# Both inner layer norms applied behind the next projection, in a one-layer decoder on eight cores

## The chip, the cores and the metric

The kernel runs on one Trainium2 chip, as one program on all 8 cores at once. The cores don't talk to each other; each computes 64 of the 512 output rows and reads all weights for itself. The metric is the device time of the slowest core in microseconds (us). TensorE (PE in the profile) multiplies, VectorE (DVE) and ScalarE (ACT) move results out of PSUM and do the element-wise work, GpSimd (POOL) helps early on, and SyncE's queue (SP) issues the weight loads.

## The reference

One decoder layer, all in float32. Three sub-layers follow each other, each with a residual and a layer norm behind it:

```
mix = concat(fox_attention, diff_attention, dilated_attention) @ w_o
x1  = layer_norm(ALPHA * x  + mix,                                ln1_g, ln1_b)
x2  = layer_norm(ALPHA * x1 + memory_cross_attention(x1, mem),    ln2_g, ln2_b)
out = layer_norm(ALPHA * x2 + conv_glu_ffn(x2),                   ln3_g, ln3_b)

layer_norm(x, g, b): (x - mean) * rsqrt(var + 1e-5) * g + b      # over the 1024 features of a row
memory_cross_attention(x, mem): q = x @ w_mq; 4 heads over 256 memory rows; (softmax(q k^T) v) @ w_mo
conv_glu_ffn(x): u = x @ w_up (1024 x 5632); causal depthwise convolution of width 3 over the rows;
                 (gelu(gate half) * value half) @ w_down (2816 x 1024)
```

Both inner norms are followed by a projection (`w_mq`, `w_up`) and feed a residual.

## The kernel before

Each core has 66 query rows (`NQ`): its 64 and 2 rows ahead of them for the convolution (`HALO`). The weights come as 130 strips of 128x1024 (512 KB) in the order of use: keys, values, queries, `wo`, `mq`, `mk`, `mv`, `mo`, then `up` and `down`. SyncE loads them in that order into a ring of slots; a load waits until its slot's last user is done (`load`).

Accuracy near float32 comes from splitting: ScalarE rounds a strip to a short format (`round_strip`, L1092, into `w_hi`), VectorE subtracts to get the rest (`split_low`, L1417, into `w_lo`), and TensorE makes three products, high by high, high by low and low by high (`project`, L716; `up`, L1015). Half of the `up` strips (quarters 0 and 2, "native") are multiplied as they are in float32 (`up_native`, L999). The split parts rotate through 8 places, so ScalarE and VectorE can be 8 strips ahead.

Every engine has its own instruction list, written out in Python in the order in which it runs; engines meet at counting semaphores alone. Around the change the order is this:

- First norm. `wo` gives 66x1024 in two PSUM banks. VectorE's `layer_norm` adds the residual into `y_rows` (L1618), takes the statistics of each half (L1620), combines them (L1622) and subtracts the mean (L1626). ScalarE's `find_rstd` makes the inverse deviation and puts it on a 66x66 diagonal (`rstd_diag`, L1225). TensorE, which ran 17 dummy products (`warm_up`, L681), multiplies each 66x128 block of `y_rows` by the diagonal, which turns it to features-by-rows and scales it at once (`turn_norm`, L837). VectorE multiplies by the weight and adds the bias (`gain_pair`, L1634) into `x1`; ScalarE rounds pairs of tiles into `in_hi` (`round_norm`, L1231), VectorE makes `in_lo` (`low_pair`, L1642).
- `mq` in two halves of its columns, 8 strips each; its result is copied to rows (`copy_queries`, L1244), turned by plain transposes (`turn_rows`, L828) and kept. `x1` is also transposed back to rows (L859) and kept as `x1_rows` for the next residual (L1662).
- Memory attention: keys are carried back onto the queries (L883, L894), softmax, memory rows weighed (`weigh_memory`, L927; `low_weighted`, L1688), `mv` (L943), then `mo`.
- Second norm: the same routines with 12 dummy products. Then the feed-forward stage: 11 groups of four `up` quarters. The result of a group is copied to rows by ScalarE (`keep_up`, L1328), turned by 4 plain transposes one group later (`turn_up`, L1026), convolved, gated, and multiplied by two `down` strips three groups later. In group 0, `x1` is also transposed back (L1063) and copied by ScalarE as the last residual (L1378); the first two `turn_up` wait for those copies, since they use the same banks.
- The tail adds that residual times ALPHA (L1798), normalizes and stores.

Of the kernel before, what the change touches and what calls it, by code (L numbers as in the profile page):

```python
# [43 lines left out]
NQ = OWN + HALO  # L44
Q0 = SEQ - NQ
# [28 lines left out]
N_COLS = COL_LAM + 4 * (HD // 2)  # L74
# [4 lines left out]
WARM_START, WARM_NORMS = 9, (17, 12)  # L79
# [15 lines left out]
NATIVE_QUARTERS = (0, 2)  # L95

# [158 lines left out]
NORM_T_BANKS = [2, 3, 0, 1]  # L255
# [18 lines left out]
def build_layer(nc, stream, x_window, x_query, mem_rows, mem_cols, params, tables, last_norm, gate_sums, out):  # L274
# [8 lines left out]
    with ctx:  # L283
# [7 lines left out]
        tab_rows = sb("tab_rows", [P, 2 * SEQ + KT * NQ])  # L291
# [19 lines left out]
        rstd_diag = sb("rstd_diag", [NQ, NQ])  # L311
        lam_s = sb("lam_s", [P, 6])
# [27 lines left out]
        in_hi = sb("in_hi", [P, KT, NQ], F32R)  # L340
        in_lo = sb("in_lo", [P, KT, NQ], F32R)
# [16 lines left out]
        x1 = tab_rows[:, 2 * SEQ:2 * SEQ + KT * NQ].rearrange("p (k q) -> p k q", k=KT)  # L358
# [12 lines left out]
        up_out = tab[:, 0:2, :]  # L371
# [7 lines left out]
        x1_rows = bias_rows[0:NQ, D:2 * D]  # L379

        x2_tok = mem_t[0:OWN, 0:4, :].rearrange("p a b -> p (a b)")
# [63 lines left out]
        ln_rows = [sem(f"ln_rows{n}") for n in range(2)]  # L445
        ln_scale = [sem(f"ln_scale{n}") for n in range(2)]
# [46 lines left out]
        res_made = sem("res_made")  # L493
# [130 lines left out]
        def _(pe):  # L624
# [79 lines left out]
            def project(kind, n, x_high, x_low, banks, halves=(0, 1), done=None, low_ready=None):  # L704
# [6 lines left out]
                for h in halves:  # L711
                    cs = slice(512 * h, 512 * (h + 1))
                    for t, (x, w) in enumerate([(x_high, hi), (x_high, lo), (x_low, hi)]):
                        if t == 2 and h == 0 and low_ready is not None:
                            pe.wait_ge(*low_ready)
                        mm = pe.matmul(ps[0:NQ, banks[h], :], x[:, n, :], w[:, cs], start=(n == 0 and t == 0),  # L716
                                       stop=(n == KT - 1 and t == 2))
# [113 lines left out]
            def turn_norm(n):  # L831

                pe.wait_ge(ln_scale[n], 1)
                for k in range(KT):
                    if k % 4 == 0:
                        pe.wait_ge(ln_rows[n], k // 4 + 1)
                    mm = pe.matmul(ps[:, NORM_T_BANKS[k // 2], (k % 2) * NQ:(k % 2 + 1) * NQ], y_rows[:, k * P:(k + 1) * P],  # L837
                                   rstd_diag[:, :], start=True, stop=True)
                    if k % 2 == 1:
                        mm.then_inc(ln_turned[n], 1)  # L840

            warm_up(WARM_NORMS[0])
            turn_norm(0)


            pe.wait_ge(scored, N_MAPS)
            for h in range(2):
                for n in range(KT):
                    if h == 0:
                        pe.wait_ge(in_hi_done[0], n // 2 + 1)  # L850
                        project("mq", n, in_hi, in_lo, MQ_BANKS, (0,), mq_half_done, (in_lo_done[0], n // 2 + 1))
                    else:
                        project("mq", n, in_hi, in_lo, MQ_BANKS, (1,))
                    if h == 1 and n == 3:
                        pe.wait_ge(mq_copied, 1)
                        turn_rows(y_rows[:, 0:512], MQ_T_BANKS[0]).then_inc(mq_turned, 1)

            for k in range(KT):
                mm = pe.transpose(ps[0:NQ, X1_BANKS[k // 4], (k % 4) * P:(k % 4 + 1) * P], x1[:, k, :], ident[:, :])  # L859
            mm.then_inc(x1_turned, 1)  # L860
            pe.wait_ge(mq_copied, 2)
            turn_rows(y_rows[:, 512:D], MQ_T_BANKS[1]).then_inc(mq_turned, 1)
# [104 lines left out]
            for n in range(4):  # L967
                memory_values(n)
                if n == 1:
                    turn_probs(1)  # L970
            for f in range(KT):
                weigh_memory(1, f)
                if f == 3:
                    turn_values(0)
            for n in range(4, KT):
                memory_values(n)
            for n in range(KT - 2):
                if n % 4 == 0:
                    pe.wait_ge(mv_hi_done, n // 4 + 1)
                project("mo", n, in_hi, in_lo, MO_BANKS, low_ready=(mv_lo_done, n // 4 + 1))  # L980
# [12 lines left out]
            def up_native(i, q):  # L993
# [3 lines left out]
                for k in (2 * q, 2 * q + 1):  # L997
                    cs = slice((k % 2) * 512, (k % 2 + 1) * 512)
                    mm = pe.matmul(ps[0:NQ, UP_BANKS[i % 2], :], x1[:, k, :], slot(u)[:, cs], start=(k == 0),  # L999
# [3 lines left out]
            def up(i, q):  # L1003
# [6 lines left out]
                for k in (2 * q, 2 * q + 1):  # L1010
                    cs = slice((k % 2) * 512, (k % 2 + 1) * 512)
                    for t, (x, w) in enumerate([(in_hi, hi), (in_hi, lo), (in_lo, hi)]):
                        if i == 0 and k == 2 * q and t == 2:
                            pe.wait_ge(in_lo_done[1], q + 1)
                        mm = pe.matmul(ps[0:NQ, UP_BANKS[i % 2], :], x[:, k, :], w[:, cs],  # L1015
# [3 lines left out]
            def turn_up(i):  # L1019
# [3 lines left out]
                if i < 2:  # L1023
                    pe.wait_ge(res_evac, i + 1)
                for j in range(4):
                    mm = pe.transpose(ps[:, UP_T_BANKS[j // 2][i % 2], j % 2 * NQ:(j % 2 + 1) * NQ], up_out[:, i % 2, j * P:(j + 1) * P],  # L1026
                                      ident[0:NQ, 0:NQ])
# [23 lines left out]
            for i in range(GROUPS):  # L1051
                for q in range(4):
                    if q == 0 and i >= 2:
                        pe.wait_ge(up_evac, i - 1)
                    if i == 0:
                        pe.wait_ge(in_hi_done[1], q + 1)
                    up(i, q)
                    if q == 1 and i >= 1:
                        turn_up(i - 1)
                if i == 0:  # L1060

                    for k in range(KT):
                        mm = pe.transpose(ps[0:OWN, RES_BANKS[k // 4], (k % 4) * P:(k % 4 + 1) * P],  # L1063
                                          x1[:, k, HALO:NQ], ident[:, :])
                    mm.then_inc(res_turned, 1)
                if i >= DOWN_LAG:
                    for j in range(2):
                        down(2 * (i - DOWN_LAG) + j).then_inc(split_used, 1)
            turn_up(GROUPS - 1)
# [8 lines left out]
        def _(act):  # L1078
# [137 lines left out]
            def find_rstd(n, rows):  # L1216
# [6 lines left out]
                chain(ins)  # L1223

# [713 lines left out]
```

## Time and profile before

| | us |
|---|---|
| time, median of 3 runs (349.77 to 350.09) | 349.82 |
| the profiled execution's own time | 349.54 |
| its span on the slowest core (core 5; the others 345.6 to 347.0) | 347.5 |
| TensorE busy in that span | 329.3 |
| VectorE busy | 220.5 |
| ScalarE busy | 186.2 |
| weights and inputs read from memory, MB | 74.29 |

The profile is one execution. Its span runs from the first to the last instruction of the slowest core; the time measured around it is about 2 us longer. TensorE's products are pipelined: a product of 512 columns is recorded with 0.39 us, but in a stream one starts every 0.23 us, so what a group of products costs is read from the distance of starts. A float32 product appears as two records, each with its own weight load (PEld); a float32 transpose as one. The granted clock is TensorE's: 1.00 is 2.4 GHz, 0.50 is 1.2 GHz.

### The profile page before, as it was taken

The numbers are of one execution on the slowest core, as the hardware profiler recorded it, in microseconds if no ns is written. First come the engines' busy times: TensorE is split into PE (matmuls) and PEld (weight loads), VectorE is DVE, ScalarE is ACT, GpSimd is POOL, SyncE is SP. The second block draws the span as 40 slices with busy tenths as digits, with TensorE's granted clock in tenths as the row PEclk, the third lists the DMA queues.
The fourth block names the chain that finished last, engine by engine and source line by source line (L and its number), as shares of the span: only waits on it lengthen the run. The fifth ranks groups of instructions, "written<-read, shape, count | busy, mean of one in ns | idle before, by whom it ended". The sixth has DMA issues, their size and how long they took to land.

```text
span 347.5 us, 4845 instructions; the slowest of 8 cores (345.6 to 347.5 us)
## 1 busy us (share of the span) xinstructions
PE 329.3 (95%) x1725; PEld 228.6 (66%) x1725; DVE 220.5 (63%) x442; ACT 186.2 (54%) x339; POOL 30.0 (9%) x23
## 2 busy tenths in 40 slices
PE   6899999999999999997999997999989999999991
PEld 5677877666777676556679997967434555555550
DVE  2741442667686376688714448646977777788876
ACT  3733413854444443757125556542886777777770
POOL 0049604250000000000000000000000000000000
PEclk9899999999999999999899999899999999999998
DMA  6999957693000323479996953999799999998001
GB/s 177 313 276 352 335 171 235 205 272 131 0 0 2 119 64 92 153 263 290 330 323 185 307 179 126 299 301 304 201 313 323 337 344 346 305 311 303 0 0 31
DMA packets 21094, 74.87 MB, mean 215 GB/s; under 512 B 2373, under 2 KB 2501, under 8 KB 20685
## 3 DMA queue, kind: packets, MB, share of 16 engines
q1 hardware_dynamic: 20618, 71.40, 63.9%
q10 hardware_dynamic: 453, 3.17, 3.3%
q8 instruction: 13, 0.21, 0.3%
q14 instruction: 10, 0.08, 0.1%
HBM read 74.29 MB, written 0.27 MB: 215 GB/s over the span
## 4 chain that ended last, share of the span: by engine, by line
PE 81%; DVE 8%; ACT 4%; issue 3%; DMA 2%; SPq 0%; DVEq 0%; ACTq 0%
PE ps L655 13%; PE ps L716 12%; PE ps L673 12%; PE ps L999 9%; PE ps L1015 8%; PE ps L883 4%; PE ps L748 4%; PE ps L782 3%; PE ps L943 2%; PE ps L927 2%; PE ps L894 2%; PE ps L1047 2%; PE ps L1041 2%; DMA x_raw<-x_window 2%; PE ps L763 2%
## 5 line engine op out<-in xcount | busy, mean ns | idle before, releaser
L1092 ACT ACTIVATE w_hi<-ring 128x1024 fp32r<-128x1024 f32 x49 | 50.8, 1053 | 34.0 <-PE ps L655 13.4
L1417 DVE TENSOR_TENSOR w_lo<-ring,w_hi 128x1024 fp32r<-128x1024 f32 x40 | 49.1, 1249 | 8.8 <-ACT w_hi L1092 8.8
L655 PE MATMUL ps<-x_hi,w_hi 128*128 128x512 f32 x64 | 27.1, 423 | 3.0 <-DVE x_lo L1435 2.9
L1169 ACT ACTIVATE prob_rows<-prob_rows,neg_max 66x512 f32<-66x512 f32 x20 | 14.4, 722 | 23.1 <-DVE neg_max L1539 23.1
L999 PE MATMUL ps<-ring,tab_rows 128*66 128x512 f32 x56 | 26.4, 593 | 0.0
L1417 DVE TENSOR_TENSOR w_lo_more<-ring,w_hi_more 128x1024 fp32r<-128x1024 f32 x16 | 19.4, 1223 | 10.4 <-ACT w_hi_more L1092 10.4
L673 PE MATMUL ps<-w_hi,x_hi 128*128 128x512 f32 x64 | 25.9, 405 | 0.0
L655 PE MATMUL ps<-x_lo,w_hi 128*128 128x512 f32 x64 | 25.6, 401 | 0.0
L655 PE MATMUL ps<-x_hi,w_lo 128*128 128x512 f32 x64 | 25.5, 398 | 0.0
L673 PE MATMUL ps<-w_lo,x_hi 128*128 128x512 f32 x64 | 25.0, 390 | 0.0
L673 PE MATMUL ps<-w_hi,x_lo 128*128 128x512 f32 x64 | 24.9, 390 | 0.0
L594 POOL TENSOR_TENSOR w_lo<-ring,w_hi 128x1024 fp32r<-128x1024 f32 x9 | 21.4, 2397 | 23.6 <-ACT w_hi L1092 23.6
L1468 DVE TENSOR_TENSOR k_lo<-ps,k_hi 128x512 fp32r<-128x512 f32 x8 | 5.5, 691 | 26.0 <-ACT k_hi L1098 26.0
L1539 DVE CUSTOM_DVE_ANT_0 prob_rows<-ps,bias_rows 66x512 f32<-66x512 f32 x20 | 13.4, 683 | 11.5 <-issue 11.1
L1337 ACT ACTIVATE bias_rows<-ps,cols 128x64 f32<-128x64 f32 x44 | 15.3, 402 | 9.6 <-PE ps L1026 9.5
L655 PEld LDWEIGHTS ps<-x_hi,w_hi 128*128 128x128 f32 x64 | 12.5, 196 | 9.7 <-DVE x_lo L1435 3.4
L1092 ACT ACTIVATE w_hi_more<-ring 128x1024 fp32r<-128x1024 f32 x16 | 16.5, 1048 | 0.0
L1417 DVE TENSOR_TENSOR w_lo_last<-ring,w_hi_last 128x1024 fp32r<-128x1024 f32 x12 | 14.5, 1219 | 1.6 <-ACT w_hi_last L1092 1.6
L673 PEld LDWEIGHTS ps<-w_hi,x_hi 128*128 128x128 f32 x64 | 12.0, 188 | 5.3 <-issue 2.9
L655 PEld LDWEIGHTS ps<-x_hi,w_lo 128*128 128x128 f32 x64 | 12.4, 194 | 2.9
L655 PEld LDWEIGHTS ps<-x_lo,w_hi 128*128 128x128 f32 x64 | 12.6, 197 | 2.4
L673 PEld LDWEIGHTS ps<-w_hi,x_lo 128*128 128x128 f32 x64 | 12.0, 188 | 2.6
(246 smaller groups left out, 742.1 us busy)
## 6 DMA issues: line engine op xcount, KB each, us to landing
ring<-stream SPq DMA_DIRECT2D x97, 512.0 KB, 11.0
extra<-stream SPq DMA_DIRECT2D x18, 512.0 KB, 10.7
forget_rows<-stream SPq DMA_DIRECT2D x7, 512.0 KB, 11.8
prob_rows<-stream SPq DMA_DIRECT2D x6, 512.0 KB, 11.0
x_raw<-x_window SPq DMA_DIRECT2D x8, 256.0 KB, 7.4
ring<-stream SPq DMA_DIRECT2D x4, 256.0 KB, 7.2
mem_t<-mem_cols ACTq DMA_DIRECT2D x1, 1024.0 KB, 11.9
mem_tok<-mem_rows ACTq DMA_DIRECT2D x1, 1024.0 KB, 15.2
```

Of the source, the lines that this page charges most:

```text
L594: pool.tensor_tensor(part(False, n), slot(u), part(True, n).bitcast(F32), ALU.subtract).then_inc(part_lo_pool, 1)
L655: mm = pe.matmul(ps[:, bank, :], w[:, rows], x[:, k, :], start=(k == 0 and t == 0), stop=(k == KT - 1 and t == 2))
L673: mm = pe.matmul(ps[:, tok, :], x[:, 2 * q + k, ts], w[:, cs], start=(q == 0 and k == 0 and t == 0), stop=(q == 3 and k == 1 and t == 2))
L716: mm = pe.matmul(ps[0:NQ, banks[h], :], x[:, n, :], w[:, cs], start=(n == 0 and t == 0), stop=(n == KT - 1 and t == 2))
L748: mm = pe.matmul(ps[0:NQ, S_BANK[m], :], q[rows, kt, :], k[rows, kt, :], start=(t == 0), stop=(t == 2))
L883: mm = pe.matmul(ps[:, MEMQ_BANKS[j % 2], h * NQ:h * NQ + WIDE], slot(u)[:, c:c + P], act_flat[:, f * NQ:f * NQ + WIDE], start=(k == 0), s ...
L999: mm = pe.matmul(ps[0:NQ, UP_BANKS[i % 2], :], x1[:, k, :], slot(u)[:, cs], start=(k == 0), stop=(k == KT - 1))
L1015: mm = pe.matmul(ps[0:NQ, UP_BANKS[i % 2], :], x[:, k, :], w[:, cs], start=(k == 0 and t == 0), stop=(k == KT - 1 and t == 2))
L1092: act.activation(part(True, n), slot(u), ACT.Copy).then_inc(part_hi, 1)
L1169: act.activation(row, row, ACT.Exp, bias=neg_max[:, m:m + 1], scale=-1.0, accum_out=den[:, m:m + 1]).then_inc(exp_done, 1)
L1337: ins = act.activation(conv[:, i % 2, j, :], ps[:, UP_T_BANKS[g][i % 2], j % 2 * NQ + HALO:(j % 2 + 1) * NQ], ACT.Identity, bias=col(COL_C ...
L1417: vec.tensor_tensor(part(False, n), slot(u), part(True, n).bitcast(F32), ALU.subtract)\
```

## The change

Both norms are no longer applied to the projection's input. With s the rows before the norm, m their mean and r their inverse deviation, the norm is r*(s*g) - r*m*g + b. So the projection multiplies s*g, and two more columns of the stationary operand, g and b themselves, give g@W and b@W as rows 66 and 67 of the same product (`NX` = 68 rows, `put_gains`). The row mix r, -r*m and 1 is a 68x66 matrix `mix`, made by one small product of `rstd_diag` with `lift` (`make_mix`, `keep_mix`), and applied where the projected rows are turned anyway: `turn_mixed` for `mq`, `turn_up` for the 11 groups. These were plain transposes against the identity and are now products with `mix`. For the residuals, `mix_res` (ALPHA times `mix`) multiplies the kept 68 rows into the banks of `mo` (`add_first_norm`) and, after group 3's `down` products, into those of `down`. The first product of either norm now needs only the sums, turned by plain transposes (`turn_sums`); the dummy products are gone. The statistics come later on every list. The up strip 0 is split ahead of the second norm instead of in it. The cast of `up_out` no longer multiplies by the validity column; that is in `mix`. The tail's multiply by ALPHA (L1798) is gone. The parameter block grows from 387 to 519 columns.

```diff
-            warm_up(WARM_NORMS[0])
-            turn_norm(0)
+            turn_sums(0, 0, (ln_rows[0], 1))
+            turn_sums(0, 1, (ln_rows[0], 2))
...
+            def turn_mixed(rows, bank, n):
+                pe.wait_ge(mix_ready, 2 * n + 1)
+                for j in range(4):
+                    mm = pe.matmul(ps[:, bank, j * NQ:(j + 1) * NQ], rows[:, j * P:(j + 1) * P], mix[:, n, :],
+                                   start=True, stop=True)
+                return mm
+            def make_mix(n):
+                pe.wait_ge(ln_scale[n], 1)
+                pe.wait_ge(ln_lifted, n + 1)
+                pe.matmul(ps[0:NX, MIX_BANKS[n], 0:NQ], lift[:, :], rstd_diag[:, :], start=True, stop=True)\
+                    .then_inc(ln_mixed, 1)
...
+                    if h == 1 and n == 2:
+                        make_mix(0)
+                    if h == 1 and n == 4:
                         pe.wait_ge(mq_copied, 1)
-                        turn_rows(y_rows[:, 0:512], MQ_T_BANKS[0]).then_inc(mq_turned, 1)
+                        turn_mixed(mq_rows[:, 0:512], MQ_T_BANKS[0], 0).then_inc(mq_turned, 1)
...
+            def add_first_norm(h):
+                pe.matmul(ps[0:NQ, MO_BANKS[h], :], mix_res[:, 0, :], x1_rows[:, 512 * h:512 * (h + 1)], start=True,
+                          stop=False)
+            add_first_norm(0)
             for f in range(KT):
                 weigh_memory(1, f)
...
+            add_first_norm(1)
...
-            for n in (KT - 2, KT - 1):
-                project("mo", n, in_hi, in_lo, MO_BANKS, (1,))
-            warm_up(WARM_NORMS[1])
-            turn_norm(1)
+            project("mo", KT - 2, in_hi, in_lo, MO_BANKS, (1,))
+            turn_sums(1, 0, (ln_rows[1], 1))
+            project("mo", KT - 1, in_hi, in_lo, MO_BANKS, (1,))
...
                 for j in range(4):
-                    mm = pe.transpose(ps[:, UP_T_BANKS[j // 2][i % 2], ...], up_out[:, i % 2, ...], ident[0:NQ, 0:NQ])
+                    mm = pe.matmul(ps[:, UP_T_BANKS[j // 2][i % 2], ...], up_out[:, i % 2, ...], mix[:, 1, :], ...)
...
                     up(i, q)
+                    if i == 0 and q == 0:
+                        turn_sums(1, 1, (ln_rows_act, 1))
...
+                if i == DOWN_LAG:
+                    for h in range(2):
+                        pe.matmul(ps[0:OWN, DOWN_BANKS[h], :], mix_res[:, 1, HALO:NQ],
+                                  x2_rows[:, 512 * h:512 * (h + 1)], start=False, stop=False, ...)
...
             round_strip(FIRST_UP)
+            act.activation(y_rows[:, 512:D], ps[0:NQ, MO_BANKS[1], :], ACT.Copy).then_inc(ln_rows_act, 1)
+            round_pair(1, 1)
+            round_strip(FIRST_UP + 1)
+            round_pair(1, 3)
+            round_strip(FIRST_UP + 2)
             find_rstd(1, NQ)
-            round_strip(FIRST_UP + 1)
-            round_norm(1)
-            for n in range(FIRST_UP + 2, FIRST_UP + LATE_PARTS):
+            for n in range(FIRST_UP + 3, FIRST_UP + LATE_PARTS):
                 round_strip(n)
...
-                vec.scalar_tensor_tensor(x2_tok[:, cs], x2_tok[:, cs], ALPHA, down_low[:, cs], ALU.mult, ALU.add)\
-                   .then_inc(res_made, 1)
```

VectorE's list at the first norm, before: `w_lo_last` and `w_lo` are splits of `mq` strips, `bias_rows` holds `y_rows`, `tab_rows` holds `x1`, `den` the statistics.

```order
L1417 TENSOR_TENSOR w_lo_last<-ring,w_hi_last 128x1024
L1618 SCALAR_TENSOR_TENSOR bias_rows<-xq_tok,ps 66x512
L1620 BN_STATS den<-bias_rows 66x6
L1618 SCALAR_TENSOR_TENSOR bias_rows<-xq_tok,ps 66x512
L1620 BN_STATS den<-bias_rows 66x6
L1622 BN_AGGR den<-den 66x2
L1626 TENSOR_SCALAR bias_rows<-bias_rows,den 66x512 x2
L1417 TENSOR_TENSOR w_lo_last<-ring,w_hi_last 128x1024
L1634 TENSOR_SCALAR tab_rows<-ps,cols 128x66 x4
L1642 TENSOR_TENSOR in_lo<-tab_rows,in_hi 128x132
```

The same place in the changed kernel, from the first gain pair (now L1695) to the split of the eighth `mq` strip; ahead of these rows stand the two L1713 that make the sums.

```order
L1695 TENSOR_SCALAR tab_rows<-ps,cols 128x66 x4
L1703 TENSOR_TENSOR in_lo<-tab_rows,in_hi 128x2x66
L1695 TENSOR_SCALAR tab_rows<-ps,cols 128x66 x2
L1703 TENSOR_TENSOR in_lo<-tab_rows,in_hi 128x2x66
L1695 TENSOR_SCALAR tab_rows<-ps,cols 128x66 x2
L1703 TENSOR_TENSOR in_lo<-tab_rows,in_hi 128x2x66 x2
L1471 TENSOR_TENSOR w_lo_last<-ring,w_hi_last 128x1024
L1471 TENSOR_TENSOR w_lo<-ring,w_hi 128x1024
L1667 BN_STATS den<-bias_rows 66x6 x2
L1669 BN_AGGR den<-den 66x2
L1671 TENSOR_SCALAR lift<-den 66x1
L1471 TENSOR_TENSOR w_lo<-ring,w_hi 128x1024
```

The statistics have moved from ahead of the gain pairs to between the splits of the sixth and seventh `mq` strips (`w_lo_last`, `w_lo`) and that of the eighth, the last row.

ScalarE's list at the second norm, before, from the inverse deviation to the loading of the table for the GELU; `w_hi...` rows are strips of `up`, `in_hi` rows the projection's input:

```order
L1218 ACTIVATE den<-den,eps 66x1
L1219 ACTIVATE den<-den 66x1
L1225 ACTIVATE rstd_diag<-ident,den 66x66
L1092 ACTIVATE w_hi<-ring 128x1024
L1231 ACTIVATE in_hi<-tab_rows 128x132 x4
L1092 ACTIVATE w_hi_more<-ring 128x1024 x2
L1092 ACTIVATE w_hi_last<-ring 128x1024
L1092 ACTIVATE w_hi_last<-extra 128x1024
L1092 ACTIVATE w_hi<-prob_rows 128x1024
L1092 ACTIVATE w_hi<-forget_rows 128x1024
L1318 ACT_TABLE_LOAD
```

In the changed kernel, the same stretch, from the second pair of the input (L1279) on:

```order
L1279 ACTIVATE in_hi<-tab_rows 128x2x66
L1137 ACTIVATE w_hi_more<-ring 128x1024
L1263 ACTIVATE den<-den,eps 66x1
L1264 ACTIVATE den<-den 66x1
L1271 ACTIVATE den<-den,cols 66x1
L1274 ACTIVATE rstd_diag<-ident,den 66x66
L1137 ACTIVATE w_hi_more<-ring 128x1024
L1137 ACTIVATE w_hi_last<-ring 128x1024
L1137 ACTIVATE w_hi_last<-extra 128x1024
L1137 ACTIVATE w_hi<-prob_rows 128x1024
L1137 ACTIVATE w_hi<-forget_rows 128x1024
L1371 ACT_TABLE_LOAD
```

The diagonal now stands behind the inputs' pairs and the first three strips, so that five strips, instead of seven and the four pairs, lie between it and the table load; in both kernels a strip, `keep_up` and one more strip follow the table load ahead of the residual's two copies (L1378, now L1430).

## Rows read from the trace of the kernel before

**Rows 1.** The page: busy time by engine, and the chain's shares by engine.
```profile
PE 329.3 (95%) x1725; PEld 228.6 (66%) x1725; DVE 220.5 (63%) x442; ACT 186.2 (54%) x339; POOL 30.0 (9%) x23
...
PE 81%; DVE 8%; ACT 4%; issue 3%; DMA 2%; SPq 0%; DVEq 0%; ACTq 0%
```
**Rows 2.** Timeline around the first norm: start, us, engine, line, operation [idle before].
```profile
159.98 3.96 PE L681 MATMUL ps<-ident 128*128 128x128 f32 x34
160.93 0.68 DVE L1618 SCALAR_TENSOR_TENSOR bias_rows<-xq_tok,ps 66x512 f32<-66x512 f32 x1
161.64 0.69 DVE L1620 BATCH_NORM_STATS2 den<-bias_rows 66x6 f32<-66x512 f32 x1
...
163.68 0.21 DVE L1622 BATCH_NORM_AGGREGATE den<-den 66x2 f32<-66x12 f32 x1
...
164.88 2.00 PE L837 MATMUL ps<-rstd_diag,bias_rows 66*128 66x66 f32 x16 [0.94 <-ACT rstd_diag L1225]
165.85 1.10 DVE L1634 TENSOR_SCALAR tab_rows<-ps,cols 128x66 f32<-128x66 f32 x4
166.48 0.31 ACT L1231 ACTIVATE in_hi<-tab_rows 128x132 fp32r<-128x132 f32 x1 [1.65 <-DVE tab_rows L1634]
...
166.89 0.62 PE L716 MATMUL ps<-w_hi,in_hi 128*66 128x512 f32 x1
...
168.98 2.35 DVE L1417 TENSOR_TENSOR w_lo<-ring,w_hi 128x1024 fp32r<-128x1024 f32 x2
...
174.24 0.59 ACT L1244 ACTIVATE bias_rows<-ps 66x512 f32<-66x512 f32 x1 [5.50 <-PE ps L716]
```
**Rows 3.** Windows: stretch, length, busy us (instructions) by engine, PEclk, DMA share, GB/s.
```profile
168.00:174.50 6.50, 6.50 (x24) 3.65 (x23) 3.15 (x6) 0.59 (x3) 0.00 (x0) 0.82 0.95 343
...
215.00:217.20 2.20, 0.00 (x1) 0.00 (x0) 2.20 (x4) 0.28 (x1) 0.00 (x0) 1.00 1.03 398
217.20:221.70 4.50, 4.47 (x26) 4.48 (x27) 1.56 (x6) 1.12 (x4) 0.00 (x0) 0.62 1.02 324
```
**Rows 4.** Timeline of TensorE around a turn by transposes in `mq`, and ahead of `wo`.
```profile
153.08 0.68 PE L782 MATMUL ps<-prob_t,v_tok 128*64 128x66 f32 x8
...
176.81 0.41 PE L828 MATMUL ps<-ident,bias_rows 66*128 66x66 f32 x4
...
177.03 0.42 PE L716 MATMUL ps<-w_hi_last,in_hi 128*66 128x512 f32 x1
```
**Rows 5.** The lines of the norm's product and of `turn_up`: records, ns each, first to last.
```profile
L837 PE MATMUL ps<-rstd_diag,bias_rows x32: 275/275/325, 164.9 to 243.1; 66*128 66x66 f32 x32
...
L1026 PE MATMUL ps<-ident,tab_rows x44: 222/226/250, 255.5 to 332.1; 66*128 66x66 f32 x44
```
**Rows 6.** Timeline from the second norm to the first `turn_up`.
```profile
237.38 0.68 DVE L1618 SCALAR_TENSOR_TENSOR bias_rows<-bias_rows,ps 66x512 f32<-66x512 f32 x1 [6.11 <-PE ps L716]
...
243.38 1.93 PE L999 MATMUL ps<-ring,tab_rows 128*66 128x512 f32 x4
...
245.17 1.05 ACT L1092 ACTIVATE w_hi_more<-ring 128x1024 fp32r<-128x1024 f32 x1
...
249.91 1.04 ACT L1092 ACTIVATE w_hi<-forget_rows 128x1024 fp32r<-128x1024 f32 x1
...
250.97 1.28 ACT L1318 ACT_TABLE_LOAD   x1
...
254.75 1.06 ACT L1378 ACTIVATE mem_t<-ps 64x512 f32<-64x512 f32 x2
...
255.47 0.44 PE L1026 MATMUL ps<-ident,tab_rows 66*128 66x66 f32 x4 [1.70 <-ACT mem_t L1378]
```
**Rows 7.** The chain that ended last: one native quarter (start, us, what).
```profile
255.90 1.72 PE ps L999 x4
```
**Rows 8.** Windows of the feed-forward stage: three groups, and one group.
```profile
275.16:299.00 23.84, 23.84 (x94) 12.44 (x93) 18.85 (x41) 17.36 (x33) 0.00 (x0) 1.00 1.01 341
...
298.77:307.11 8.34, 8.34 (x34) 4.28 (x32) 6.67 (x15) 6.17 (x13) 0.00 (x0) 1.00 0.98 303
```

More of the change, by code:

```diff
@@ L44 @@
 NQ = OWN + HALO
+NX = NQ + 2
 Q0 = SEQ - NQ
@@ L95 @@
 NATIVE_QUARTERS = (0, 2)
+SPLIT_QUARTERS = [q for q in range(4) if q not in NATIVE_QUARTERS]
 def is_native(kind, n):
@@ L311, in build_layer @@
         rstd_diag = sb("rstd_diag", [NQ, NQ])
+        lift = sb("lift", [NQ, NX])
+        mix = sb("mix", [NX, 2, NQ])
+        mix_res = sb("mix_res", [NX, 2, NQ])
         lam_s = sb("lam_s", [P, 6])
@@ L715, in project @@
                             pe.wait_ge(*low_ready)
-                        mm = pe.matmul(ps[0:NQ, banks[h], :], x[:, n, :], w[:, cs], start=(n == 0 and t == 0),
+                        mm = pe.matmul(ps[0:width, banks[h], :], x[:, n, 0:width], w[:, cs],
+                                       start=(n == 0 and t == 0 and fresh),
                                        stop=(n == KT - 1 and t == 2))
@@ L1024, in turn_up @@
                     pe.wait_ge(res_evac, i + 1)
+                pe.wait_ge(mix_ready, 3)
                 for j in range(4):
-                    mm = pe.transpose(ps[:, UP_T_BANKS[j // 2][i % 2], j % 2 * NQ:(j % 2 + 1) * NQ], up_out[:, i % 2, j * P:(j + 1) * P],
-                                      ident[0:NQ, 0:NQ])
+                    mm = pe.matmul(ps[:, UP_T_BANKS[j // 2][i % 2], j % 2 * NQ:(j % 2 + 1) * NQ],
+                                   up_out[:, i % 2, j * P:(j + 1) * P], mix[:, 1, :], start=True, stop=True)
                 mm.then_inc(up_turned, 1)
@@ L1062, in _ @@
                     for k in range(KT):
[L1063 to L1064 removed]
+                        mm = pe.transpose(ps[0:NX, RES_BANKS[k // 4], (k % 4) * P:(k % 4 + 1) * P],
+                                          x1[:, k, :], ident[:, :])
                     mm.then_inc(res_turned, 1)
+                    make_mix(1)
                 if i >= DOWN_LAG:
@@ L1608, in _, with moments @@
                 split_low(n)
-            def layer_norm(n, res, banks, half_done, last):
+            def moments(n):
                 for h in range(2):
-                    cs = slice(512 * h, 512 * (h + 1))
-                    if h == 0:
-                        vec.wait_ge(*half_done)
-                    else:
-                        vec.wait_ge(split_used, last + 1)
-                    chain(vec.scalar_tensor_tensor(y_rows[:, cs], res[:, cs], ALPHA, ps[0:NQ, banks[h], :], ALU.mult,
-                                                   ALU.add))
-                    vec.bn_stats(stats[:, h, :], y_rows[:, cs]).then_inc(ln_stats[n], 1)
+                    vec.bn_stats(stats[:, h, :], y_rows[:, 512 * h:512 * (h + 1)]).then_inc(ln_stats[n], 1)
                 vec.wait_ge(ln_stats[n], 2)
```

204 lines of the change are left out of this document (125 added, 79 removed).

## The prediction

> **What bounds the kernel now.** I read the busy times and the chain's shares first. The reader is to see TensorE busy for 95% of the span and 81% of the last chain on it, with VectorE at 63% and ScalarE at 54% [rows 1]. So in most places a microsecond more or less on TensorE is one of the whole, and the places to look for are those where it waits. I then read the timeline around the first norm [rows 2], the windows by stage [rows 3, 8], and the timeline of the second norm [rows 6]. TensorE waits at four places that the change touches: 0.94 us for the inverse deviation in the first norm, behind dummy products that run for 3.96 [rows 2]; 2.20 us before the memory rows are weighed [rows 3]; 1.70 us at the first `turn_up`, for ScalarE's copy of the residual [rows 6]; and in the second norm, where dummy products fill it. In the feed-forward stage it never waits: busy 23.84 of 23.84 us over three groups, 8.34 of 8.34 in one group, at full clock [rows 8].
>
> **First norm and `mq` (-2.0).** Before, VectorE is through with the split ahead at 160.93 and the first `mq` product starts at 166.89 [rows 2]. After, the same split is followed by three small copies of g and b (I take 0.2 + 0.1 + 0.2), two sums of 0.68, and the transposes of the second half; the gain pairs, low parts and a rounding of 0.31 follow [rows 2]. That puts the first sum at 161.5, the second at 162.9, the first pair at 163.2 and the first product at about 163.85, 3.0 us earlier. But this head start isn't kept: VectorE's list is now eight pairs and four low parts (about 3.2, to 166.1), the splits of the sixth and seventh strips (2.35 for two [rows 2], to 168.4), and then, new ahead of the eighth, the statistics: 2 x 0.69 + 0.21 and the small `lift`, to 170.1. The eighth split takes 1.2 and ends at 171.35. TensorE would have finished the first seven strips at 169.15 to 170.25 (the later one with 3.4 us at half clock behind the long idle), so it waits for that split, and the half ends at about 172.05. Before, it ended at 174.04, just ahead of the copy at 174.24 [rows 2]; the window over it has a granted clock of 0.82, so low clock is in both [rows 3]. Gain 2.0.
>
> **The turning product in `mq` (+1.5), `make_mix` (+0.25).** A turn of four transposes takes 0.22 us from 176.81 to the next product at 177.03 [rows 4]. The new one is four float32 products: stationary 128 columns, moving 66. The norm's own product has just this shape, 16 records in 2.00 us [rows 2], thus 0.125 a record, and its records last 275 ns against 222 for a turning transpose [rows 5]. Eight records are 1.00, so +0.76 a turn with 0.24 for the old one. The bounds: a product with a moving side of the same 66 columns but a stationary side of 64 goes at 0.68/8 = 0.085 a record [rows 4], which gives 0.68 and +0.44; if the price were the transposes' own, nothing. I take 0.76, since the shape is equal. Two turns in `mq` are +1.5. `make_mix(0)` is one small product, two records, 0.25.
>
> **The residual in `mo`'s banks (+0.86).** Each `add_first_norm` is one float32 product of 512 columns, two records of 0.43 [rows 7]. The first falls into the 2.20 us in which TensorE waits for ScalarE anyway [rows 3] and costs nothing; without that cover it is another 0.86. The second is on the path.
>
> **Second norm and first `turn_up` (+0.9).** I count from E, when `mo`'s first half ends, 237.33, just ahead of VectorE's sum at 237.38 [rows 6]. Before, `up`'s first product starts at 243.38, E+6.05 [rows 6], and the first `turn_up` at 255.47, E+18.14. After, the first pairs don't wait for the statistics and TensorE can start about E+2, some 4 us sooner, but what it then reaches sooner is a wait for ScalarE. ScalarE's list is what counts: copy, pairs and two strips to about E+6.6; then the inverse deviation, which waits for VectorE's copy 0.6, pairs and low parts 2.8, a split 1.22, statistics 1.59 and about 2.4 of VectorE's own waits as I place them, E+8.6; the four small operations to E+9.8; five strips at the 0.95 seen from 245.17 to 249.91 [rows 6], E+14.55; then from the table load at 250.97 through two strips and `keep_up` to the residual's copies and `turn_up` at 255.47, 4.5 [rows 6]: E+19.05. That is 0.9 later than before. TensorE, there some 3 us sooner, waits 5.65 us in place of 1.70.
>
> **The clock behind that wait (+1.7).** In 217.20 to 221.70, behind the idle 2.20 us, the granted clock is 0.62 [rows 3]: (1 - 0.62) x 2 x 4.5 = 3.4 us at 1.2 GHz, in which 1.7 us of full-clock work are lost. Behind the 1.70 idle us of the first `turn_up` it did not show such a fall, and later in the stage it is 1.00 [rows 8]. An idle of 5.65 should cost it: +1.7, from 0 to 3.4.
>
> **`turn_up` (+8.4).** Eleven turns, 44 records before [rows 5], each now +0.76. TensorE is the bound there, so all of it counts. At 0.44 a turn it would be 4.8; at a price as the transposes', 0.
>
> A rule bears on this term. By the trace, 16 records of this shape take 2.00 us [rows 2], while transposes of the same block take a quarter. The Trainium skill, "TensorE: Matmul & The Clock Gate", section "LDWEIGHTS (loading the stationary operand)", says that loading takes the number of columns over 1.2 in ns, 107 for 128 columns; an estimate by it is 0.86 a turn, 0.14 under the row's, and the total would be 1.8 lower. Its section "Back-to-back issue gap" gives an isolated gap of columns over 2.4 plus 2.5 ns, 30 for 66 columns, by which eight records were 0.24 and the turn would cost what it did. The row speaks against the second, which is rival B.
>
> **x2 into `down` (+1.7).** Two float32 products of 512 columns, four records: 1.72 [rows 7], on a TensorE with no gap.
>
> **At nothing:** the wider rows (68 for 66; TensorE goes by its moving columns, 512 as before); the parameter block's 132 further columns, loaded at the start behind strips of 512 KB; ScalarE's and VectorE's small operations of the second `mix`, since VectorE is busy 12 to 19 of 23.84 us there [rows 8]; the tail's dropped multiply by ALPHA, where VectorE waits for TensorE; and the weight stream. That one has DMA share 1.01 over three groups [rows 8], but with TensorE never waiting, and a stage that gets slower needs it less. If `mix` were late at the first `turn_up`, its products would wait for it; it needs E+9.8 and then one product, well ahead of E+19.
>
> **Sum:** -2.0 + 1.5 + 0.25 + 0.86 + 0.9 + 1.7 + 8.4 + 1.7 = +13.3. From the profiled 349.54 that is 362.8; the median lies 0.3 above the profiled one: 363.0.
>
> **The rivals.** B, the product turns at the price of transposes, because only moving columns count. 13 turns less by 0.76 are -9.9: about 353. For it: the transposes also move 66 columns each and go at 0.22 for four [rows 4], so the array can pass such blocks at that pace. Against: rows 2 and 5, and the record lengths. A half-way pitch (0.085) gives 13 x 0.32 = 4.2 less, 358.8. C, the other side, faster than before: the feed-forward stage goes by the weight stream (share 1.01, 341 GB/s [rows 8]), so that 8.4 + 1.7 on TensorE are hidden beside it, and the norm, no longer ahead of `up`'s first slots, frees them sooner, so that the stream restarts earlier. Then -2.0 + 1.5 + 0.25 + 0.86 leaves the part ahead at +0.6 and the earlier stream gives up to 3 back: 347 to 349. It decides from the point where TensorE shows waits inside the stage, and it shows none. D, the clock goes otherwise: no fall behind the first `turn_up`'s wait, 361.2; a second one in `mq` that the eighth split doesn't cover, or the second norm's short waits falling as well, 364.7. E, the second norm is earlier than I place it: if VectorE's waits are shorter, the inverse deviation comes up to 2 us earlier and the turn with it, 361. That nothing changes would need two of these at once.
>
> **How the numbers follow.** The forecast with D and E, which all keep the turn's price: 0.78. The half-way pitch: 0.08. B: 0.08. C: 0.04. No change: 0.02. The likeliest's own range is 360 to 366: below, no clock fall and an earlier norm; above, a second fall and the first `add_first_norm` uncovered. The range of 8 in 10 reaches down to the half-way pitch with something off: 357.0 to 366.5. Faster by over 0.2% (about what a measurement of this kernel tells from no change) has 0.04, within it 0.02, slower 0.94.
>
> **What would show it.** The records of the new `turn_up`: 88, a turn of 1.00 us from first record to the next product; 0.25 would be B, 0.68 the half-way. A group in the middle of the stage at 9.1 in place of 8.34. A wait of 5 to 6 us at the first `turn_up`, released by ScalarE's residual copy, with a granted clock of 0.5 behind it. The first `mq` product near 163.9 and a wait at its eighth strip, released by VectorE. The forecast is wrong if TensorE waits for DMA inside the feed-forward stage, or if its turns show less than 0.6 more.

## The result: 361.08 us, 3.1% slower

The changed kernel takes 361.08 us (median of 4 runs, 359.65 to 363.94) against 349.95 for the kernel before on the same chip: ratio 1.0306, 95% interval 1.0269 to 1.0344. The forecast was 363.0 with a range of 357.0 to 366.5, so direction and range held. The sum came out 1.9 us high, and not because each term was right: several missed in opposite directions, as the next parts show. Here and in the experiments, the ratios leave out executions in which two or more cores ran at a lower clock throughout and took 3% or more longer.

The profiled execution took 360.93 us. Its page, with the lines that answer to [rows 1]: TensorE is busy 4.6 us more although the dummy products of both norms are gone, and the span is 11.5 us longer, so 6.9 us of idle time have come on top.

```profile
PE 333.9 (93%) x1715; PEld 228.2 (64%) x1715; DVE 220.4 (61%) x446; ACT 185.4 (52%) x339; POOL 33.8 (9%) x23
...
PE 74%; DVE 10%; DMA 4%; ACT 3%; issue 3%; SPq 2%; POOL 1%; DVEq 0%; ACTq 0%
...
L1058 PE MATMUL ps<-mix,tab_rows 68*128 68x66 f32 x88 | 12.0, 282 | 5.6 <-issue 5.6
```

The list of cores (span, granted clock) says which core to compare. The slowest is now core 1; before it was core 5.

```profile
core 1: 359.0 us, clock 0.974
...
core 5: 356.7 us, clock 0.979
```

Core 1 is 2.7 us late already when `wo` ends, in code that wasn't changed: in its first 100 us TensorE waits 2.9 us for VectorE's `x_lo` and, once for 1.7 us, for a split. Core 5 waits only half as long for the same kinds of thing (last two lines).

```profile
PE ps L667 <- DVE x_lo L1489: 2.9, 2, 2.4
PE ps L728 <- DVE w_lo L1471: 1.7, 1, 1.7
...
PE ps L667 <- DVE x_lo L1489: 1.3, 2, 1.2
PE ps L667 <- DVE w_lo L1479: 0.8, 1, 0.8
```

So I read the change from core 5, which in both profiles ends `wo` at about 160.1: its span went from 347.5 to 356.7, +9.2. The other 2 us of the whole are the late core. Before, the eight spans lay within 1.9 us; now within 3.1.

First, TensorE, VectorE and ScalarE of core 5 around the first norm (timeline, columns as in [rows 2]):

```profile
161.91 1.06 PE L841 MATMUL ps<-ident,bias_rows 66*128 66x66 f32 x8 [1.89 <-DVE bias_rows L1713]
163.50 0.42 PE L728 MATMUL ps<-w_hi,in_hi 128*68 128x512 f32 x1 [0.53 <-ACT in_hi L1279]
...
169.05 1.22 DVE L1471 TENSOR_TENSOR w_lo<-ring,w_hi 128x1024 fp32r<-128x1024 f32 x1
...
170.42 0.42 PE L728 MATMUL ps<-w_hi,in_hi 128*68 128x512 f32 x1 [0.33 <-DVE w_lo L1471]
...
171.34 0.60 ACT L1293 ACTIVATE bias_rows<-ps 68x512 f32<-68x512 f32 x1 [1.45 <-PE ps L728]
```

`mq` starts at 163.50 (before 166.89) and its first half is copied at 171.34 (before 174.24, [rows 2]). The wait for the eighth strip's split is there, but only 0.33 us long. The low clock that the prediction reckoned with in `mq` is there too, on all eight cores of this profile, where before it was on five; on core 5 it is this window (columns as in [rows 3]):

```profile
164.40:167.80 3.40, 3.40 (x9) 1.85 (x8) 3.22 (x6) 0.32 (x1) 0.00 (x0) 0.50 0.97 312
```

Second, the stretch from the second norm on. The only wait of TensorE (last line), and on ScalarE the two copies of the residual. The turn's wait is listed as "issue", which names no engine; but in the code this turn needs the first of these copies, which ends about half-way between 252.93 and 253.99, just ahead of 253.61. Below it the windows of what follows:

```profile
252.93 1.06 ACT L1430 ACTIVATE mem_t<-ps 68x512 f32<-68x512 f32 x2
...
253.61 1.94 PE L1058 MATMUL ps<-mix,tab_rows 68*128 68x66 f32 x8 [5.63 <-issue]
```

```profile
253.61:259.90 6.29, 6.29 (x15) 3.38 (x16) 3.30 (x10) 2.63 (x6) 0.00 (x0) 0.50 1.00 300
262.00:275.00 13.00, 13.00 (x55) 7.09 (x54) 7.54 (x18) 7.50 (x17) 0.00 (x0) 1.00 1.01 340
299.59:308.49 8.90, 8.90 (x38) 4.95 (x37) 6.66 (x15) 6.08 (x11) 0.00 (x0) 1.00 0.96 313
```

The windows (columns as in [rows 3]) show TensorE at half clock, 0.50, for 6.29 us behind the 5.63 idle ones; full clock after that; and one group of the feed-forward stage, from turn to turn, at 8.90 us where it was 8.34 [rows 8]. The turn in it, and the x2 product at the `down` banks (timeline of TensorE):

```profile
276.76 1.93 PE L1112 MATMUL ps<-mem_t,mix_res 68*64 68x512 f32 x4
278.62 1.93 PE L1030 MATMUL ps<-ring,tab_rows 128*68 128x512 f32 x4
...
299.59 1.00 PE L1058 MATMUL ps<-mix,tab_rows 68*128 68x66 f32 x8
300.43 1.88 PE L1030 MATMUL ps<-extra,tab_rows 128*68 128x512 f32 x4
```

From the start of the turn to the next product it is 0.84 us, where the transposes took 0.24: 8 records at 0.105 on average, not the 0.125 that I took from the norm's product. The x2 products take 1.86.

Third, where the memory rows are weighed. TensorE of core 5, the windows of the wait and of what follows; in [rows 3] the second had 0.62:

```profile
213.50:216.40 2.90, 1.51 (x15) 1.31 (x14) 2.55 (x5) 0.79 (x3) 0.00 (x0) 1.00 0.70 227
216.40:221.00 4.60, 4.60 (x38) 4.01 (x36) 3.24 (x8) 2.68 (x8) 0.00 (x0) 1.00 1.01 370
```

The wait is 1.39 in place of 2.20 and the clock no longer falls. No step of the prediction had that.

### The profile page after: what moved, and what is told of

The parts are those of the page before. It is cut to its first block, busy times and chain, and to the rows that moved or that the text cites. A ratio compares the mean times of both kernels' runs of the same rounds, so it can differ in the third digit from the quotient of the medians.

```text
span 359.0 us, 4833 instructions; the slowest of 8 cores (355.9 to 359.0 us)
## 1 busy us (share of the span) xinstructions
PE 333.9 (93%) x1715; PEld 228.2 (64%) x1715; DVE 220.4 (61%) x446; ACT 185.4 (52%) x339; POOL 33.8 (9%) x23
## 4 chain that ended last, share of the span: by engine, by line
PE 74%; DVE 10%; DMA 4%; ACT 3%; issue 3%; SPq 2%; POOL 1%; DVEq 0%; ACTq 0%
PE ps L685 11%; PE ps L1030 10%; PE ps L667 8%; PE ps L728 8%; PE ps L1046 7%; DVE w_lo L1471 4%; DMA tab_rows<-tables 4%; PE ps L907 4%; PE ps L761 4%; PE ps L1058 3%; PE ps L1079 3%; PE ps L795 3%; PE ps L967 2%; PE ps L1073 2%; PE ps L918 2%
## 5 line engine op out<-in xcount | busy, mean ns | idle before, releaser
L1471 DVE TENSOR_TENSOR w_lo<-ring,w_hi 128x1024 fp32r<-128x1024 f32 x40 | 51.7, 1312 | 10.8 <-ACT w_hi L1137 10.3
L1030 PE MATMUL ps<-ring,tab_rows 128*68 128x512 f32 x56 | 26.4, 594 | 0.0
L606 POOL TENSOR_TENSOR w_lo<-ring,w_hi 128x1024 fp32r<-128x1024 f32 x9 | 22.5, 2518 | 17.6 <-ACT w_hi L1137 17.6
L1058 PE MATMUL ps<-mix,tab_rows 68*128 68x66 f32 x88 | 12.0, 282 | 5.6 <-issue 5.6
L1058 PEld LDWEIGHTS ps<-mix,tab_rows 68*128 68x128 f32 x88 | 12.3, 204 | 7.5 <-issue 6.1
```

Of the source, the lines that this page charges most:

```text
L606: pool.tensor_tensor(part(False, n), slot(u), part(True, n).bitcast(F32), ALU.subtract).then_inc(part_lo_pool, 1)
L1030: mm = pe.matmul(ps[0:NX, UP_BANKS[i % 2], :], x1[:, k, :], slot(u)[:, cs], start=(k == 0), stop=(k == KT - 1))
L1058: mm = pe.matmul(ps[:, UP_T_BANKS[j // 2][i % 2], j % 2 * NQ:(j % 2 + 1) * NQ], up_out[:, i % 2, j * P:(j + 1) * P], mix[:, 1, :], start=T ...
L1471: vec.tensor_tensor(part(False, n), slot(u), part(True, n).bitcast(F32), ALU.subtract)\
```

## The experiments

All are compared with runs of the kernel before on the same chip (its medians 350.2 to 350.6 there). The changed kernel was not run again beside them; where a run is set against it, its 361.08 is from the result above, with the kernel before at 349.95.

### 1. The kernel before, with the turn as a float32 product

```diff
-  mm = pe.transpose(ps[:, UP_T_BANKS[...]...], up_out[:, i % 2, j * P:(j + 1) * P], ident[0:NQ, 0:NQ])
+  mm = pe.matmul(ps[:, UP_T_BANKS[...]...], up_out[:, i % 2, j * P:(j + 1) * P], ident[0:NQ, 0:NQ], start=True, stop=True)
```

> The kernel before, with one edit: the four turning transposes of turn_up are float32 products with the 66x66 identity (same result, 11 turns). Theory A, the load of a 128-column float32 stationary operand sets the pitch of such a product: a turn goes from 0.25 us to 0.84 us, as in the changed kernel, so 11 x 0.6 = +6.6 us, 356.5 us in all. Theory B, only the moving columns count: no change. The prediction's own price, 1.00 a turn, would be +8.4.

Measured: 357.83 us, ratio 1.0198 (1.0167 to 1.0230), which is +6.9, where 6.6 was expected. From the first to the last turn, a core without a fall of the clock behind the first (core 3) takes 82.12 us for what takes 76.46 before: 0.57 for each of 10 turns. Timeline of the slowest core:

```profile
265.51 1.00 PE L1026 MATMUL ps<-ident,tab_rows 66*128 66x66 f32 x8
266.35 1.88 PE L999 MATMUL ps<-ring,tab_rows 128*66 128x512 f32 x4
```

The same 0.84. Rival B, products at the price of transposes, is out. Four of eight cores also show a new stretch of 3.4 us at half clock behind the first turn, although the wait ahead of it is the 1.7 us of before; what tips it there stays open. The slowest core is one of the four, so 6.9 holds up to 1.7 us of lost clock; the turns alone are the 5.7 us of core 3, and some 6.2 with the eleventh.

### 2. The changed kernel, with plain turns

```diff
-  mm = pe.matmul(..., up_out[:, i % 2, j * P:(j + 1) * P], mix[:, 1, :], start=True, stop=True)
+  mm = pe.transpose(..., up_out[0:NQ, i % 2, j * P:(j + 1) * P], ident[0:NQ, 0:NQ])
```

> The changed kernel with turn_up as transposes of the first 66 rows again; it leaves out the second norm's mix there, so the feed-forward stage works on rows that aren't normalized. Theory A: 11 turns are shorter by 0.6, so -6.6 us against the changed kernel, 354.5 us. Theory B, the turns were partly hidden beside the weight stream: less than 3 us come back. The wait at the first turn_up and the low clock behind it stay as they are in both.

Measured: 354.97 us, ratio 1.0123 (1.0091 to 1.0155): 6.1 us of the 11.1 come back. By the ratios it is 6.4. Nothing of the turns had been hidden.

### 3 and 4. ScalarE's copies earlier, in the changed kernel and in the one before

```diff
             find_rstd(1, NQ)
-            for n in range(FIRST_UP + 3, FIRST_UP + LATE_PARTS):
+            round_strip(FIRST_UP + 3)
+            keep_up(0)
+            act.wait_ge(res_turned, 1)
+            for h in range(2):
+                act.activation(x2_rows[...], ps[0:NX, RES_BANKS[h], :], ACT.Copy).then_inc(res_evac, 1)
+            for n in range(FIRST_UP + 4, FIRST_UP + LATE_PARTS):
                 round_strip(n)
```

(In the kernel before, the same lines stand behind all its strips, ahead of the table load.)

> The changed kernel, with keep_up(0) and the residual's two copies moved up on ScalarE's list, behind the fourth up strip after the second norm, ahead of four strips and the table load. Theory A, the 5.6 us wait at the first turn_up is nothing but the order of ScalarE's list, and the low clock behind it is its consequence: the wait goes, the clock stays at 1.00 there, and of 5.6 + 3.1 = 8.7 us some 2 to 3 come back as a wait at the second turn_up, because ScalarE's strips are then later: -6 us, 355 us. Theory B, TensorE runs into the weight stream or into the splits instead: less than 3 us gained.

> The kernel before, with keep_up(0) and the residual's two copies moved ahead of the table load on ScalarE's list. Theory A: its 1.70 us wait at the first turn_up goes, the stage behind it is bound by TensorE, so -1.7 us, 348.2 us. Theory B, the stage is paced by the weight stream and what is gained at its start is lost later: no change.

Measured: 355.18 us, ratio 1.0124 (1.0059 to 1.0190), 5.9 less than the changed kernel; and 348.05 us, ratio 0.9935 (0.9911 to 0.9960), by which it is 2.3 less than before, a little more than the 1.7 of the wait; 1.7 lies inside the interval (1.4 to 3.1). TensorE's waits in the first of the two (engine and line, what ended it, us, times, longest):

```profile
PE ps L1058 <- ACT tab_rows L1373: 1.6, 1, 1.6
```

The first turn no longer waits at all, and the second waits 1.6 us for `keep_up(1)`, a little less than the 2 to 3 that was expected; behind it three of the eight cores have a stretch of 3.4 us at half clock. Of the 8.7 us at that place about 6 were to be had by nothing but the order of one engine's list.

### 5. The changed kernel, with dummy products in the wait

```diff
             def turn_up(i):
+                if i == 0:
+                    warm_up(23, 4)
```

> The changed kernel, with 23 dummy products of 128x128 into a free bank ahead of the first turn_up's waits (5.4 us of work into a wait of 5.6). Theory A, of the loss around the first turn_up 3.1 us are low clock that follows the idle time, and not the wait itself: the first turn_up starts where it did, the granted clock stays at 1.00 behind it, -3.1 us, 358 us. Theory B, the low clock comes from something else at that place: it stays, no change.

Measured: 359.66 us, ratio 1.0274 (1.0241 to 1.0307). By the median only 1.4 less than the changed kernel (1.1 by the ratios, whose intervals overlap), where 3.1 was expected; but one core in that profile was 4 us late before the first norm (a 6.3 us wait for `x_lo`). By cores it is clear: from the first to the last turn 84.3 us on all eight, against 87.0 to 87.4 without the dummies, so 2.9 less; and the window behind the wait is at full clock (core 0):

```profile
254.50:261.30 6.80, 6.80 (x27) 3.54 (x28) 4.43 (x11) 4.35 (x9) 0.00 (x0) 1.00 1.01 291
```

The half clock is a consequence of the idle time, and costs 2.9 us of its own.

### 6. The first norm changed, the second as before

The edit takes the changed kernel and puts back for the second norm what the diff removed: dummy products and scaled diagonal, plain `turn_up`, ALPHA in the tail, 66 rows in `up`. `mq`, `turn_mixed`, `make_mix(0)` and `add_first_norm` stay.

> The first norm as in the changed kernel (mixed behind mq, its residual added in mo's banks), the second norm and all behind it as in the kernel before (12 dummy products, the scaled diagonal, turn_up by transposes, the residual in the tail). Theory A, the first norm's part is a gain and all of the loss is the second's: from the end of wo to the end of mo 1.6 us less than before, the same from there: 348.3 us. Theory B, the gain of the first part exists only as long as the second norm takes it up: 350 us.

Measured: 348.60 us, ratio 0.9953 (0.9934 to 0.9972), 1.7 less than before. From the end of `wo`'s last product to the end of `mo`'s last it takes 76.4 us on seven of eight cores, against 77.0 to 78.6 before on seven and 75.4 on core 6, whose clock never fell there. So with the first norm alone changed the kernel is faster, but by the clock: against the core without a fall the changed stage is 1.0 longer. Experiment 9 gets the same 348.60 us by dummy products and without any of the change.

### 7 and 8. Three orders changed as well

```diff
+            warm_up(8)
             turn_sums(0, 0, (ln_rows[0], 1))
...
-            moments(0)
             split_low(FIRST_MQ + 7)
+            moments(0)
...
-                    if h == 1 and n == 2:
+                    if h == 1 and n == 4:
                         make_mix(0)
-                    if h == 1 and n == 4:
+                    if h == 1 and n == 6:
```

with the early copies of 3 and 4: once with the first norm alone changed, once with both.

> As the run with the first norm only, and three orders changed: 8 dummy products ahead of the first norm's turns, the split of the eighth mq strip ahead of the statistics (with make_mix and the first mixed turn two strips later), and keep_up(0) with the residual's copies ahead of ScalarE's table load. Theory A: -1.6 of the first norm, -1.7 of the copies as measured, and -1.5 because mq then neither waits for its eighth strip nor runs at low clock: 345 us. Theory B, the clock falls in mq all the same and the shorter path gives nothing: 346.6 us.

> The changed kernel with the early copies on ScalarE's list, and in the first norm the 8 dummy products and the eighth split ahead of the statistics. Theory A: -6 as measured for the copies, -1.5 in the first norm: 353.5 us, still above the kernel before, since 13 mixed turns and the second norm's residual product stay. Theory B, with those waits gone the form as changed reaches the kernel before: 350 us or less.

Measured: 345.21 us, ratio 0.9874 (0.9853 to 0.9896), the fastest of all; and 352.66 us, ratio 1.0073 (1.0045 to 1.0102), both near what was expected (345 and 353.5). TensorE's waits on the slowest core of the first of them:

```profile
PE ps L669 <- DVE x_lo L1484: 3.4, 3, 2.3
PE ps L695 <- POOL ident L599: 1.5, 1, 1.5
PE ps L954 <- DVE gated L1759: 1.4, 1, 1.4
PE ps L730 <- DVE in_hi L1614: 0.8, 1, 0.8
PE ps L730 <- ACT in_hi L1274: 0.5, 1, 0.5
```

The wait at the first turn is gone, and between the first norm and the last product no core shows a stretch at half clock; `mq`'s first half takes 6.0 us from its first product in place of 7.6. From the end of `wo` to the end of `mo` it is 74.8 us on all eight cores, 0.6 less than the 75.4 of the old form without a fall of the clock. That is what mixing the first norm gives beyond the clock; the rest of the 5.1 us comes from the clock and from the earlier copies. The kernel before with the cures of experiments 4 and 9 together was not run; an estimate from their 2.3 and 1.7 is 346.3 us, about 1 above this run.

With both norms mixed the kernel is 2.3 us slower than before and 7.5 slower than the other run. Not all of that is TensorE work: the second turn waits 1.6 us, and behind it seven of the eight cores have 3.4 us at half clock, 1.7 us lost. Core 0:

```profile
PE ps L1059 <- ACT tab_rows L1374: 1.6, 1, 1.6
...
257.70:261.10 3.40, 3.40 (x7) 1.18 (x6) 1.83 (x5) 1.83 (x5) 0.00 (x0) 0.50 1.01 329
```

So of the 7.5 about 3.3 are that place and some 4 are left: 8 us of turns and x2 products, less what the second norm gives. With this wait gone the kernel with both norms mixed would be at 349.4 by an estimate from these numbers, level with the kernel before or a little under it, and above the one with the first norm alone; it was not run.

### 9. The kernel before, with dummy products while the memory rows are weighed

```diff
             for f in range(KT):
+                if f == 3:
+                    warm_up(8, 4)
                 weigh_memory(1, f)
```

> The kernel before, with 8 dummy products of 128x128 (1.9 us) in the 2.2 us in which TensorE waits for VectorE while the memory rows are weighed. Theory A: the low clock of 3.4 us that 7 of 8 cores show behind that wait follows the idle time, and what the changed kernel does there (one product of the residual in it, a wait of 1.4 us) avoids it; the dummies avoid it too and the stretch from there to the end of mo is 1.6 us shorter: 348.3 us. Theory B: the low clock is set off elsewhere, and the changed kernel's 1.7 us there has another cause: no change.

Measured: 348.60 us, ratio 0.9947 (0.9928 to 0.9967), 1.6 less by the medians. Windows of core 0, the wait and what follows it:

```profile
212.00:217.00 5.00, 4.57 (x41) 4.38 (x40) 4.71 (x7) 1.85 (x5) 0.00 (x0) 1.00 0.76 229
217.00:221.50 4.50, 4.50 (x42) 4.50 (x41) 3.08 (x8) 3.34 (x8) 0.00 (x0) 1.00 0.98 354
```

All eight cores keep their clock there. The residual's product that the change put into this wait did the same by the way.

### 10. The product turn with half its stationary columns

```diff
-  mm = pe.matmul(ps[:, ...], up_out[:, i % 2, j * P:(j + 1) * P], ident[0:NQ, 0:NQ], ...)
+  mm = pe.matmul(ps[0:64, ...], up_out[:, i % 2, j * P:j * P + 64], ident[0:NQ, 0:NQ], ...)
```

> The kernel with turn_up as float32 products by the identity, but each loads and turns only the first 64 of its 128 columns; the other half of the features is left out (their partitions keep old values). The number of products and their 66 moving columns are the same. Theory A, the load of the stationary columns sets the pitch until the moving side does: a turn goes from 0.8 us to between 0.45 and 0.6, so 2.5 to 4 us less than with the full products, 353 to 355 us. Theory B, each product has a fixed price of its own: as with the full products, 357 us.

Measured: ratio 1.0155 (1.0110 to 1.0199), +5.4 us over the kernel before, some 1.5 under the full products, but with overlapping intervals; what the cores without a fall of the clock show is 0.9. Both theories missed. Timeline, and the records of the turn (count, shortest, median and longest in ns):

```profile
264.17 0.68 PE L1026 MATMUL ps<-ident,tab_rows 66*64 66x66 f32 x8
264.78 1.93 PE L999 MATMUL ps<-ring,tab_rows 128*66 128x512 f32 x4
...
L1026 PE MATMUL ps<-ident,tab_rows x88: 222/222/272, 255.5 to 338.9; 66*64 66x66 f32 x88
```

The turn itself is 0.61 in place of 0.84, but the whole stage gives back only 0.09 a turn (81.24 against 82.12 us from first to last), because the products on both sides start later (0.33 from the last product ahead to the turn, where it was 0.23, and another 0.05 behind it). Inside the turn the records start 0.058 apart after the first, where with 128 columns it is 0.112. So the loaded columns set the pitch of such products, and the change of shape costs something beside it; what makes the neighbours late, the run doesn't settle.

## Why the prediction came out as it did

On core 5, from the end of `wo`:

| step of the prediction | forecast | measured |
|---|---|---|
| first norm, `mq`'s first half | -2.0 | -2.8 |
| two mixed turns and `make_mix(0)` | +1.75 | +1.4 |
| residual in `mo`'s banks, memory stage | +0.9 | -0.8 |
| second norm to first `turn_up` | +0.9 | +0.4 |
| half clock behind that wait | +1.7 | +3.1 |
| `turn_up` | +8.4 | +6.2 |
| x2 into `down` | +1.7 | +1.9 |
| late core | 0 | +2 |

(Second row: from the end of `mq`'s first half to the weighing of the memory rows, 29.45 us before and 30.81 now. Third: from there to the end of `mo`'s first half, 33.84 and 33.08. Fourth: from that end to the first turn, 18.14 and 18.57. `turn_up`: 11 times 0.57; the last of them is hardly seen in the span, so the rows sum to 9.4 without the late core, and the span of core 5 grew by 9.2.)

On core 5 the sum was thus 4 us too high, 13.3 for 9.2. That the whole came within 1.9 us of the forecast is partly luck: the late core, which no term stood for, filled half of the gap.

**What held.** That TensorE's work counts in full in the feed-forward stage: experiments 1 and 2 price the turns from both sides with 6.9 us (of which up to 1.7 is clock) and 6.1, and no wait for a DMA appeared. That the second norm's gain ends in a wait for ScalarE: forecast 5.65, measured 5.63. That this wait brings the clock down.

**The turn's price** was the largest miss: 0.57 to 0.60 for 0.76. It even falls under one of the signs that I had set for being wrong, turns with less than 0.6 more: from turn to turn a group grew by 0.57, and a turn up to the next product by 0.60. The term that was mis-sized is the 0.125 a record, from 16 records in 2.00 us [rows 2]. Those 2.00 us are busy time, from the first start to the end of the last record, which lasts 0.275 itself [rows 5]. By the starts of the single records in the trace, the norm's product goes at 0.112 after a first step of 0.162, and the mixed turn at the same 0.112 after a first step of 0.06. So it was no other surroundings: the row had the right pitch in it, and I read it by its ends where I should have read it by its starts. By 0.112 the turn would have been 0.90 and its term 0.66. The half-way bound was read the same wrong way, 0.68/8 = 0.085; those records start 0.06 apart.

The Trainium skill, "TensorE: Matmul & The Clock Gate", section "LDWEIGHTS (loading the stationary operand)", gives columns over 1.2 in ns, 107 for 128 columns; the estimate by it stood in the prediction as 0.86 a turn, and the measured 0.84 agrees. For 64 columns it gives 53 ns, and the starts in experiment 10 are 58 ns apart. A transpose doesn't go by it in these traces: it loads 128 columns as well, and its records start 0.06 apart.

```profile
L1026 PEld LDWEIGHTS ps<-ident,tab_rows x44: 138/141/145, 255.4 to 332.1; 66*128 66x128 f32 x44
```

**The memory stage** missed by its sign. The prediction hid the first residual product in the 2.20 us wait and stopped there. It had itself read that 1.7 us were lost to low clock behind this wait [rows 3], and did not ask what a shorter wait does to it. Experiment 9 shows that this is the 1.7: with dummy products in the wait, the clock stays up on all eight cores.

**The half clock behind the first `turn_up`** lasted 6.29 us of work, not 3.4: 3.1 lost against 1.7, and experiment 5 gives 2.9. The other end of my bounds, 3.4, was the nearer one; I had carried the fall seen behind 2.20 idle us over unchanged to one behind 5.6.

**The eighth split** came 1.1 us sooner than forecast, half of it because the sums were ready at 162.4 and not 162.9, half because the gain pairs and low parts on VectorE took 2.8 and not 3.2 us, and the wait for it was 0.33, not up to 2.

**The rivals.** B falls with experiment 1. Its half-way form, 0.44 a turn, doesn't fall so clearly: 0.57 lies between it and the 0.76 of the forecast, and nearer to it. C falls with experiments 1 and 2, since nothing was hidden. D came in neither form: the clock did fall behind the first turn, for longer than in the forecast, and no further fall came in `mq` or in the second norm; its 361.2 us is near the result by chance. E was a matter of 0.5 us.

**The late core** was no step at all. The measured time is that of the slowest of eight cores, and in the profile which one it is, and by how much, was settled in the first 100 us. It is no accident of one execution: in the four of the changed kernel the slowest core's span is 1.1 to 4.4 us over the median of its eight, 2.6 on average, and in 26 of the kernel before it is 0.4 to 2.6 over, 1.4 on average. By the median core the change costs 9.8 us, and about 1.2 of the 11.1 is the late core. Whether the change has a part in it stays open.

## What to carry to other kernels

Before a scale is moved behind a projection, count how often the projection's result is turned. With two turns it was worth 0.6 us here, once the orders around it were right; with 11 turns, on an engine without a gap, each transpose that becomes a float32 product is paid in full. Price the repeated operation from the distance of its records' starts, not from their busy time. And look at the order of the list that ends a wait before anything else: here it gave 2.3 us to the kernel before and 5.9 to the changed one. A wait of TensorE can cost more than itself, by the half clock behind it: 1.7 us more behind 2.2, and 3.1 more behind 5.6.

## What the runs showed of the hardware

- TensorE's clock went to its lower level (1.2 GHz) for 3.4 us behind a wait of 2.2 us (7 of 8 cores of the kernel before), and for 6.8 behind one of 5.6 (all eight of the changed kernel). It stayed at 2.4 GHz behind 1.39 us, and where these two waits were filled with dummy products.
- The idle time alone doesn't decide it. Behind 1.7 us the clock stayed in the kernel before and fell on four cores in experiment 1; behind 1.6 it fell on three cores in experiment 3 and on seven in experiment 8. In the first norm of the kernel before, behind dummy products and 0.94 idle us, it fell on five of eight cores.
- The records of a float32 product of 66 moving columns start 0.112 us apart with 128 stationary columns and 0.058 with 64, two records a product; those of a float32 transpose of the same block 0.06, one record each.
- Single cores were 1 to 4 us later than the others after the first 100 us, in code that the change doesn't touch, and the slowest core's time shows it.
